# FFN loop of a hybrid decoder layer: the low parts of the C12 pieces are made behind the C21 sums and products

## The edit

In the loop of VectorE, on side 1, the low parts of pieces 2 and 3 (C12) are no longer made after the two C22 sums and ahead of the two C21 sums. They stand behind the C21 sums and the four products of pieces 4 to 7, ahead of the low parts of pieces 4 to 7. Nothing is added or taken away.

```diff
                         sum_up(name, sub, 1, i)
                     for c in {"C11": (0, 1), "C12": (2, 3), "C21": (4, 5, 6, 7)}.get(name, ()):
                         mult(c, i)
-                    for c in {"U4": (0, 1), "C22": (2, 3), "C21": (4, 5, 6, 7)}.get(name, ()):
+                    for c in {"U4": (0, 1), "C21": (2, 3, 4, 5, 6, 7)}.get(name, ()):
                         low_part(c, i)
             adds()
```

## The program it belongs to

```python
h = _rms_norm(x, ffn_norm_g)
x = x + (jax.nn.silu(h @ w_gate) * (h @ w_up)) @ w_down
```

## The kernel as it stood

| what | value |
|---|---|
| time, median of 3 runs (lowest, highest) | 1276.38 us (1272.83, 1278.0) |
| span of the profiled execution, first to last instruction | 1269.0 us |
| the profiled execution's own device time | not listed apart from the three runs above |
| TensorE matmul busy | 1240.3 us, 98% of the span |
| VectorE busy | 854.1 us, 67% |
| GpSimd busy | 502.4 us, 40% |
| ScalarE busy | 455.5 us, 36% |
| mean granted TensorE clock, share of full | 0.998 |
| chain that ended last, share of TensorE | 77% |
| low parts `al`, line 2042, x88 | 74.1 us, mean 886 ns |

### One profiled run, no edit

The page is one execution under the profiler, slowest core; times in us unless marked ns, Lnnn a source line. Parts: engine busy times, 40 slices in busy tenths (PEclk is TensorE's granted clock), DMA queues, the critical chain, the costliest instruction groups (busy, mean ns, idle before and its releaser), DMA issues.

```text
span 1269.0 us, 26336 instructions
## 1 busy us (share of the span) xinstructions
PE 1240.3 (98%) x9696; PEld 1183.9 (93%) x9696; DVE 854.1 (67%) x1622; ACT 455.5 (36%) x1042; POOL 502.4 (40%) x426
## 2 busy tenths in 40 slices
PE   9999999999999999899999999999999999999998
PEld 9999888888887899899999999999999999999998
DVE  7698898989977756995464646465555564555545
ACT  7212544545455263434141413132323223232320
POOL 1231533232320025325363645454645545444540
PEclk9999999999999999999999999999999999999999
DMA  7214053435337020013232232424151515120213
GB/s 247 74 55 161 28 178 117 139 106 165 115 128 260 19 67 18 1 35 133 100 116 96 84 135 74 157 65 166 41 190 34 197 33 198 33 66 33 66 42 141
DMA packets 60449, 130.47 MB, mean 103 GB/s; under 512 B 15568, under 2 KB 27984, under 8 KB 59856
## 3 DMA queue, kind: packets, MB, share of 16 engines
q1 hardware_dynamic: 55360, 128.90, 30.8%
q10 hardware_dynamic: 5024, 0.68, 0.3%
HBM read 120.09 MB, written 43.28 MB: 129 GB/s over the span
## 4 chain that ended last, share of the span: by engine, by line
PE 77%; DVE 8%; issue 6%; POOL 4%; DMA 3%; ACT 1%; SPq 0%; DVEq 0%; POOLq 0%; ACTq 0%
PE ps L442 23%; PE ps L443 22%; PE ps L444 22%; POOL ring L686 3%; DVE al L2042 2%; PE ps L920 1%; DMA raw<-in_w_stream 1%; PE ps L889 1%; PE ps L955 1%; DVE sg L2092 1%; PE ps L962 1%; PE ps L939 1%; DMA rawf<-in_w_ffn 1%; PE ps L885 1%; PE ps L899 1%
## 5 line engine op out<-in xcount | busy, mean ns | idle before, releaser
L686 POOL TENSOR_TENSOR ring<-rawf,ring 128x512 fp32r<-128x512 f32 x184 | 243.4, 1340 | 269.5 <-ACT ring L1508 264.0
L1508 ACT ACTIVATE ring<-rawf 128x512 fp32r<-128x512 f32 x180 | 109.3, 624 | 315.6 <-PE ps L444 193.6
L2104 DVE TENSOR_TENSOR y<-ps,y 128x362 f32<-128x362 f32 (+1 forms) x264 | 141.1, 535 | 118.0 <-PE ps L444 118.0
L1614 DVE SCALAR_TENSOR_TENSOR uc<-uc,small 128x1024 f32<-128x1024 f32 x240 | 193.3, 865 | 0.3
L442 PE MATMUL ps<-ah,ring 128*128 128x364 f32 (+1 forms) x528 | 172.6, 327 | 0.4 <-DVE al L2042 0.4
L443 PE MATMUL ps<-al,ring 128*128 128x364 f32 (+1 forms) x528 | 172.3, 326 | 0.0
L444 PE MATMUL ps<-ah,ring 128*128 128x364 f32 (+1 forms) x528 | 172.2, 326 | 0.0
L442 PE MATMUL ps<-mh_a,ring 128*128 128x272 f32 x384 | 112.2, 292 | 8.1 <-DVE tA L2085 5.2
L443 PE MATMUL ps<-ml_a,ring 128*128 128x272 f32 x384 | 111.3, 290 | 0.0
L444 PE MATMUL ps<-mh_a,ring 128*128 128x272 f32 x384 | 111.3, 290 | 0.0
L443 PE MATMUL ps<-ml_c,ring 128*128 128x272 f32 x384 | 110.8, 288 | 0.0
(11 more groups left out here) (230 smaller groups left out, 3219.7 us busy)
## 6 DMA issues: line engine op xcount, KB each, us to landing
rawf<-in_w_ffn SPq DMA_DIRECT2D x132, 256.0 KB, 2.8
raw<-in_w_stream SPq DMA_DIRECT2D x26, 512.0 KB, 4.7
skt<-in_kT_c SPq DMA_DIRECT2D x32, 384.0 KB, 5.3
sv<-in_v_c SPq DMA_DIRECT2D x32, 384.0 KB, 5.5
xr<-in_xT SPq DMA_DIRECT2D x8, 544.0 KB, 5.5
out_yT<-y SPq DMA_DIRECT2D x8, 544.0 KB, 2.7
y<-in_xT SPq DMA_DIRECT2D x1, 3264.0 KB, 13.8
out_nv_p<-vn SPq DMA_DIRECT2D x32, 64.0 KB, 1.7
```

The source lines that it names most:

```text
L686: pool.tensor_tensor(ring[:, slot, 1, :], src, ring[:, slot, 0, :].bitcast(F32), ALU.subtract).then_inc(fw_lo, 1)
L1508: act.activation(ring[:, slot_of(j), 0, :], rawf[:, r, :], ACT.Copy).then_inc(fw_hi, 1)
L1614: dve.scalar_tensor_tensor(out=dst, in0=src, scalar=w, in1=dst, op0=ALU.mult, op1=ALU.add).then_inc(s, 1)
L2104: dve.tensor_tensor(y[:, oc, b0:b0 + bn], bank(banks[m % len(banks)], bn), y[:, oc, b0:b0 + bn], ALU.add).then_inc(dn_y, 1)
```

## Forecast, written ahead of the run

TensorE, busy 98% of the span, was taken to bound the FFN loop, so only its waits could change. The terms -5.2 us (passages) and +2.4 us (tail) sum to -2.8 us: 1273.6 us, between 1269.5 and 1278.0.

## Measured

Run time went down by 0.5%.

The changed kernel takes 1270.08 us (median of 6 runs, 1266.23 to 1272.69), the kernel before in the same comparison 1275.72 us (1272.83 to 1282.39). The ratio is 0.995, with a 95% interval of 0.9929 to 0.997: 5.6 us faster by the medians, between 3.8 and 9.1 us by the interval.

A forecast was written before the change was run, and what follows sets the result against it.

The forecast's parts named there:

- Main cause of the outcome: Passage between loop iterations: TensorE's nine waits for C21, behind the C12 low parts, vanish, giving back up to 5.2 us.
- The low parts were slow because of GpSimd: VectorE before C21: the C12 low-part pair takes 2.98 us where GpSimd works, 0.78 us in the last iteration without it.
- The size of the passages: Passages between FFN loop iterations: nine TensorE waits, 5.2 us together, so up to 5.2 us given back.
- The tail: Last iteration: down product begins 2.8 us later, awaiting low parts; an old 0.4 us wait goes; about 2.4 us lost.
- The strongest rival, another wait that eats the gain: FFN loop: TensorE meets another wait, for weight block or GpSimd-stretched product; only tail cost remains, 1278.8 us; no separate chance given.

## Afterwards

### Why the prediction was right about the mechanism and half the size

The prediction added two terms: 5.2 us back in the loop and 2.4 us lost at its end, a gain of 2.8 us (1273.6 us, 0.2%), with no change beyond 0.5% as the likeliest outcome. Measured were 1270.08 us and a ratio of 0.995 (0.9929 to 0.997): inside the range of 1269.5 to 1278.0 us, the right way, but twice the size.

**Main cause of the outcome: right.** At each passage to the next pass of the loop, TensorE waited to overwrite a PSUM bank that the last sum of the pass, C21, had still to read, and C21 stood on VectorE behind the two C12 low parts. With these low parts behind C21 the nine waits are gone: the first two products of the next pass (5 and 1) take 54.11 us instead of 61.79 in nine passes, 0.85 us less in each. That is the gain; 0.8 us of it is lost elsewhere in the passes and 2.26 us at the end of the loop. With the old order kept and product 1 alone sent to another bank, products 5 and 1 take 54.10 us (1271.02 us for the kernel, in which a new wait of the edit costs some of the gain ahead of the loop's full passes). So it is the bank, and not that the multiplications and high parts behind C21 come earlier.

**The low parts were slow because of GpSimd: right, and now shown.** The prediction gave the pair of C12 low parts 2.98 us where GpSimd works and 0.78 us in the last pass, where it does not. With the order of before and only the first operand taken from PSUM (which leaves out the true low parts), all twenty low parts took 423 to 430 ns, and the nine passes became 7.7 us shorter. The GpSimd instructions of the kernel before at the pair that began at 1108.03 (start, duration), and the pair of the last pass, when GpSimd's last instruction had ended at 1238.99:

```profile
1107.77 1.49 POOL L686 TENSOR_TENSOR ring<-rawf,ring 128x512 fp32r<-128x512 f32 x1 [1.36 <-ACT ring L1508]
1109.41 1.30 POOL L711 TENSOR_TENSOR rawf<-rawf 128x512 f32<-128x512 f32 x1
...
1239.57 0.78 DVE L2042 TENSOR_TENSOR al<-sg,ah 128x272 fp32r<-128x272 f32 x2
```

The two low parts of the pair that began at 1108.03 ended at 1109.56 and 1111.01, each 0.30 us after the end of one of these GpSimd instructions. The same holds for all sums, multiplications and low parts of 272 columns of the kernel before from 560 us on. Of the 248 with both operands in SBUF, 79 took 645 ns or more, and each of these ended 0.30 us after a GpSimd instruction that it had run beside; the others took at most 486 ns. Of the 200 with an operand in PSUM, 95 ran wholly beside a GpSimd instruction, and none took over 445 ns. VectorE's sums of the kernel before fall in two kinds, here by minimum, median and maximum in ns:

```profile
L2085 DVE TENSOR_TENSOR tA<-ps,tA x80: 423/441/443, 586.3 to 1237.8; 128x272 f32<-128x272 f32 x80
...
L2085 DVE TENSOR_TENSOR u<-tA,tB x40: 427/433/1529, 588.1 to 1233.0; 128x272 f32<-128x272 f32 x40
...
L2085 DVE TENSOR_TENSOR tA<-tA,ps x20: 422/424/439, 644.5 to 1240.8; 128x272 f32<-128x272 f32 x20
```

In these groups a sum with an operand from PSUM took at most 443 ns; with both from SBUF the longest took 1529. The Trainium skill says in "SBUF — State Buffer", section "Who interferes with whom", that a VectorE instruction with two SBUF inputs contends with a GpSimd instruction that reads SBUF and one with at most one SBUF input, outside the two-port modes, does not. The traces here agree, by the durations above.

**The size of the passages: the step that failed.** "That gives back up to 5.2 us" took the idle time listed for the nine waits as the whole cost of the waits, and so as the upper bound of what the passages can give. The passages gave back 7.68 us. TensorE around one of the nine waits, in the kernel before:

```profile
1110.39 0.29 PE L443 MATMUL ps<-ml_a,ring 128*128 128x272 f32 x1
1110.52 0.29 PE L444 MATMUL ps<-mh_a,ring 128*128 128x272 f32 x1
1111.40 0.40 PE L442 MATMUL ps<-mh_a,ring 128*128 128x272 f32 x1 [0.59 <-DVE tA L2085]
1111.64 0.29 PE L443 MATMUL ps<-ml_a,ring 128*128 128x272 f32 x1
1111.76 0.29 PE L444 MATMUL ps<-mh_a,ring 128*128 128x272 f32 x1
```

Without a wait a matmul starts 0.125 us after the one before, while that one still runs for 0.29 us. Here the step over the wait is 0.88 us and the next one 0.24. The wait cost (0.88 - 0.125) + (0.24 - 0.125) = 0.87 us, while its idle time reads 0.59: 0.16 us, by which neighbouring records otherwise overlap, and 0.12 us of a slow first step do not count as idle. The 0.87 us comes from starts alone; how it divides rests on the ends of the matmuls, which the profile models. The other eight waits show the same pair of steps, with 0.27 to 0.91 us listed as idle and 0.56 to 1.20 us for the step. Nine times 0.28 us is 2.5 us, and 5.2 + 2.5 = 7.7 us is what the passages gave back. The Trainium skill says in "TensorE: Matmul & The Clock Gate", section "Step-by-step: what each phase is for", that the drain of one matmul overlaps the fill of the next; the 0.29 us records that start 0.125 us apart agree with such an overlap, but no run here measures the drain itself.

**The tail: right.** In the last pass the down product follows at once and needs the low parts that were moved. Forecast were about 2.4 us, measured +2.80 for the later start of the last down product and -0.54 for the wait that fell away in it, 2.26 us together. With the last pass alone put back into the old order the down product starts 3.08 us after product 4 begins, instead of 5.80, and the kernel took 1265.62 us. With the low parts behind the C21 sums but ahead of the four multiplications it starts after 4.38 us (1268.70 us).

**The strongest rival, another wait that eats the gain: a small part of it came.** It was forecast as a full loss of the gain (1278.8 us), by a wait for a weight block or for a multiplication that GpSimd stretches. What came stands at neither place. In the changed kernel the stretch of products 7 and 4 on side 1 grew by 0.97 us in nine passes. It is of the same kind as the old wait, one step earlier: product 4 overwrites the bank that the C12 sum reads, and the C12 sum stands behind the two C11 low parts. All the slow steps of TensorE there are the first ones of product 4, in six of the nine passes, and in each of the six product 4 begins 0.05 to 0.06 us after the first C12 sum ends. None is long enough to be listed as a wait. One of them in the changed kernel, VectorE first and then TensorE:

```profile
1036.41 0.78 DVE L2085 TENSOR_TENSOR u<-ps,u 128x272 f32<-128x272 f32 x2
...
1036.89 0.40 PE L442 MATMUL ps<-t,ring 128*128 128x272 f32 x1
```

The two C12 sums start 0.35 us apart, so the first of them, of 0.43 us, ends at 1036.84. The clearest case is in the kernel with the low parts ahead of the four multiplications, where the profile names the wait; VectorE first, then TensorE:

```profile
834.74 2.97 DVE L2042 TENSOR_TENSOR al<-sg,ah 128x272 fp32r<-128x272 f32 x2
837.63 0.78 DVE L2085 TENSOR_TENSOR u<-ps,u 128x272 f32<-128x272 f32 x2
...
838.11 0.39 PE L442 MATMUL ps<-t,ring 128*128 128x272 f32 x1 [0.31 <-DVE u L2085]
```

**The sum.** The term of the passages was forecast as -5.2 and is -6.9 net of that 0.97 us and of -0.19 us elsewhere in the passes; with the tail the traces give -4.64 us. The rest up to the -5.6 us of the medians lies within the interval (-3.8 to -9.1 us) and is not told apart from the spread of the runs. In the four experiments too the medians show 1.5 to 3.7 us more gain than the traces, each time within the interval; the four share one set of runs of the kernel before, so they do not count four times, and whether something outside the loop adds to the gain stays open.

### What to carry to other kernels

A sum that frees a PSUM bank for the next matmuls comes ahead of work that is only needed later, above all ahead of two-operand SBUF work that GpSimd can stretch to nearly four times its length (2.98 us for 0.78); the last pass of a loop, where that later work is needed at once, is best written out with its own order (it cost 2.26 us of 6.9 here). A short wait of a pipelined TensorE costs more than its listed idle time: count it by the distance between matmul starts, here 0.87 us for 0.59 listed. Where a part of the kernel that was not touched spreads by several microseconds from run to run, compare pass by pass in the traces and take the timed median as a check.

### What the runs showed of the hardware that had not been expected

The untouched part ahead of the FFN loop seems to decide much of the spread between runs. In the six traces TensorE began the loop's first products between 575.43 and 580.41 us, though the code up to there is the same, while the nine passes of the five kernels without the old wait agree within 0.84 us (591.75 to 592.59). The kernel before, measured 17 times beside the experiments, took 1271.61 us at a mean granted clock of 0.996 of the full 2.4 GHz and 1280.19 us at 0.992. The loop itself ran at 1.00 in the profiles of the kernel before and the changed one, and the lower stretches (0.97 and 0.98) lay ahead of 600 us, with one more of 0.98 from 1240 us to the end in the kernel before. TensorE had been busy 94 to 100 us of each 100 ahead of 600 us in both traces; what lowered the clock in one and not in the other was not examined.

Taking one operand from PSUM freed a VectorE subtraction from GpSimd's hold altogether (423 to 430 ns, against up to 1536 ns for the low parts of the kernel before). GpSimd's instruction across that pair took 1.49 us, as in the kernel before.
